# A decoder layer on eight cores: PSUM banks shared out 3/2/3 instead of 2/2/4, down projection by pairs of token tiles, output squares on VectorE

## The chip, the cores and the metric

The kernel runs on the 8 cores of one Trainium2 chip. Each core computes one batch element of the layer alone; nothing is sent between cores, and the time of a run is that of the slowest core, in microseconds (us). A core has five engines with a queue each: TensorE (PE; its weight loads are listed apart as PEld), VectorE (DVE), ScalarE (ACT), GpSimd (POOL) and SyncE (SP). Matmuls write to PSUM, of which a core has eight banks of 128 x 512 fp32 values.

## What is computed

```python
u = rmsnorm(x, g_pre)
proj = u @ w_in            # conv gates, conv input, q, 3 pairs of k/v, branch gates
mixed = concat(rmsnorm(short_conv(...)), rmsnorm(nsa(...)))
h = x + rmsnorm(mixed @ w_out, norm_mix_post)
# nsa: compressed, selected and windowed attention, 8 heads of 64, masked softmax, gated sum
hn = rmsnorm(h, norm_x_pre)            # cross attention, 4 heads of 256, 256 memory tokens
ox = softmax(hn @ w_q_x, k_mem) @ v_mem
h = h + rmsnorm(ox @ w_o_x, norm_x_post)
g, up = split(rmsnorm(h, norm_ffn_pre) @ w_gate_up)
h = h + rmsnorm((silu(g) * up) @ w_down, norm_ffn_post)
```

D_MODEL is 1024, the hidden width of the last part 2816, the sequence 4096 tokens. Matmuls are in bf16 with fp32 sums; norms and the residual are fp32.

## The kernel before

**Chunks and streams.** The 4096 tokens are worked in 8 chunks c of 512 tokens, each four token tiles tt of 128. For a chunk there are three lists of stages: attention (projections, compression, short convolution, then the branches `cmp`, `win` and `slc`), cross (output projection `out` with i=0, cross attention, output projection `out` with i=1) and FFN (`gu` gate and up, `down`, `fin`). Each stage has a weight; `merged` lays the lists side by side in a common time and sorts them, and every engine walks through the one resulting list in that order. So cross(c) lies between the `slc` tiles of chunk c+1, and FFN(c) lies beside the projections, `cmp` and `win` of chunk c+2. Behind the attention of chunk 7 only FFN(6), cross(7) and FFN(7) are left: nothing lies beside them. Below, "the bare end" is this stretch.

**PSUM.** Three rings of banks: SC (2 banks, scores), O (2, attention sums), B (4, everything dense: `out`, `qx`, `xs`, `xv`, `gu`, `down` and the transposes of cross and FFN). A ring hands its banks out in turn; the first matmul into a bank waits for the event `bank_read` of the use before (`free_bank`).

**Attention tile.** One tile is a score matmul into SC (L627), an exponential by ACT from SC into a buffer P (L919), for tiles on the diagonal or window edge a mask by POOL (L1089 to L1097), and up to four value matmuls of 65 columns from P into O (L649). `branch` puts the value matmuls LOOK = 3 tiles behind the score.

**Output projection** (`pe_out`, L695). For each token tile two halves hf of 512 columns, 8 matmuls each, each half in its own B bank, handed out in four parts of 2 matmuls with attention tiles between them. When a half ends, ACT squares it and sums the row (`act_square`, L818, plus a read of the accumulator); POOL adds the two sums (L1073), scales (L1046) and takes the power -1/2 (L1047); DVE multiplies each half by this and by the gain (L1463) and adds it to the residual H (L1465), from `dve_post`. Only when both L1463 of a tile are done are its two banks free.

**Down projection** (`pe_down`, L760). For each half hf, six weight slots u of 512 KB (4 blocks of 128 rows, the last 2); each slot is used by all four token tiles, which hold the four B banks through the six slots. After hf=0 the stage `half` squares (ACT) and copies (DVE, L1498) the four banks; after hf=1 the stages `fin` do what follows `out`: squares, root, `dve_post`, store of H, load of the next chunk's H and gains by SP.

**Weights.** The ring WB has 5 slots. POOL issues the load for use n+5 at the place in its order where use n ends (`pool_reload`, L1042, from a bf16 copy in HBM), after a wait for PE.

Of the kernel before, what the change touches and what calls it, by code (L numbers as in the profile page):

```python
# [204 lines left out]
def ffn_stages(c):  # L205

    out = []

    def add(w, *stage):
        out.append((w, stage))  # L210

    for ct in range(22):
        for half in range(2):
            for part in range(4):
                add(0.5, "gu", c, ct, half, part)
    for hf in range(2):
        for u in range(6):
            for tt in range(4):
                add(1.0 if u < 5 else 0.5, "down", c, hf, u, tt)
        if hf == 0:  # L220
            add(2.0, "half", c)
    for tt in range(4):
        add(2.0, "fin", c, tt)
    add(0.0, "refill", c)
    return out
# [83 lines left out]
def lay_out(S, known):  # L309
# [49 lines left out]
    with es:  # L359
# [43 lines left out]
        SUMS = sb("SUMS", [128, 48], F32); RS = sb("RS", [128, 48], F32); POWER = sb("POWER", [128, 8], F32); CONVS = [sb("CONV%d" % i, [128, 20], F32) for i in range(2)]  # L403
        junk = sb("junk", [128, D], BF16)
# [664 lines left out]

        def pool_pair(col, *t):  # L1070
# [4 lines left out]
            if t[0:2] == ("out", 0):  # L1075
                CONV = CONVS[t[2] % 2]
                pool_root(1.0 / D, CONV[:, 8 + t[3]:9 + t[3]], col, *t)
            else:
                pool_root(1.0 / D, EPS, col, *t)

# [559 lines left out]
```

## Time and profile before

| | |
|---|---|
| runs shown | 3018.83, 3301.6 and 3336.71 us (median 3301.6) |
| the profiled execution | 3017.05 us, span of its slowest core 3016.0 us |
| PE, DVE, ACT, POOL busy | 2587.6, 1454.4, 1446.2, 789.6 us |
| chain that ended last | PE 66%, ACT 12%, DVE 7%, issue 6%, DMA 5%, POOL 3% |
| HBM read, written | 356.40 MB, 48.76 MB |

The profiled execution is one of the undisturbed kind, as is the run of 3018.83 us; the median of the three runs is that of two disturbed ones, some 10% longer. All sums below are made against the 3017 us. In the profile "busy" of PE counts a matmul from its start to its modelled end, so 512-column matmuls that follow each other every 0.22 us are each shown with 0.38 us.

### The profile page before, as it was taken

What the parts mean: (1) busy time and instruction counts of PE and PEld (TensorE: products, weight loads), DVE (VectorE), ACT (ScalarE), POOL (GpSimd) and SP (SyncE); (2) the same over time, 40 slices, a digit from 0 to 9 for tenths busy, and PEclk for the clock granted to TensorE, in tenths of its full rate; (3) what the DMA queues carried; (4) which work ended last, traced back from release to release, by engine and by line L of the source; (5) the groups of instructions that cost most, each with busy time, mean ns of one, the idle gap of its engine ahead of it and who ended that gap; (6) DMA issues with size and microseconds to landing.
All of it is one profiled execution on the core that took longest, in us unless ns stands there. A gap on an engine that the chain in (4) does not pass through costs nothing.

```text
span 3016.0 us, 50888 instructions; the slowest of 8 cores (2990.6 to 3016.0 us)
## 1 busy us (share of the span) xinstructions
PE 2587.6 (86%) x17285; PEld 1324.8 (44%) x17600; DVE 1454.4 (48%) x3185; ACT 1446.2 (48%) x3020; POOL 789.6 (26%) x1906
## 2 busy tenths in 40 slices
PE   3665898988899888998899888998889988899687
PEld 1343434434453354544544355543545434543333
DVE  5554555445655446544464534554346542343443
ACT  1251355136622684147822588236982259931321
POOL 2231142134312423133222422123122241112121
PEclk8767869998999899998999899998999979999899
DMA  8737838953253314523154321543115331135233
GB/s 156 145 67 184 200 72 180 245 151 133 84 184 116 112 64 141 177 93 119 57 181 145 112 79 50 193 133 112 64 43 175 112 119 57 43 102 171 91 133 132
DMA packets 113711, 371.39 MB, mean 123 GB/s; under 512 B 16688, under 2 KB 25392, under 8 KB 113328
## 3 DMA queue, kind: packets, MB, share of 16 engines
q0 software_dynamic: 73600, 261.51, 31.1%
q1 hardware_dynamic: 39856, 106.62, 10.2%
q8 instruction: 143, 2.34, 0.3%
q14 instruction: 112, 0.92, 0.1%
HBM read 356.40 MB, written 48.76 MB: 134 GB/s over the span
## 4 chain that ended last, share of the span: by engine, by line
PE 66%; ACT 12%; DVE 7%; issue 6%; DMA 5%; POOL 3%; SPq 1%; DVEq 0%; POOLq 0%; ACTq 0%; another core or an unknown queue 0%
PE psb L695 27%; PE psb L760 10%; PE pss L627 9%; ACT P L919 7%; PE pso L649 5%; ACT junk L818 3%; PE pss L588 3%; PE pso L588 3%; DMA WA<-wa 2%; PE pss L526 2%; PE pso L526 2%; DVE TH L1463 1%; PE psb L500 1%; POOL RS L1047 1%; POOL P L1093 1%
## 5 line engine op out<-in xcount | busy, mean ns | idle before, releaser
L919 ACT ACTIVATE P<-pss 128x512 bf16<-128x512 f32 (+1 forms) x1728 | 870.4, 530 | 374.1 <-PE pss L627 350.7
L695 PE MATMUL psb<-UTBF,WB 128*128 128x512 bf16 x3238 | 798.9, 385 | 30.8 <-DVE AT L1492 16.3
L695 PEld LDWEIGHTS psb<-UTBF,WB 128*128 128x128 bf16 x3328 | 313.7, 99 | 357.8 <-DVE AT L1492 18.8
L627 PE MATMUL pss<-QS,KE 128*128 128x512 bf16 (+3 forms) x1063 | 395.7, 376 | 77.2 <-ACT P L919 63.6
L649 PEld LDWEIGHTS pso<-VV,P 128*128 128x128 bf16 x4224 | 274.2, 99 | 190.0 <-POOL P L1093 17.8
L760 PE MATMUL psb<-WB,AT 128*128 128x512 bf16 x1354 | 352.9, 392 | 5.2 <-issue 2.7
L649 PE MATMUL pso<-VV,P 128*128 128x65 bf16 x4224 | 321.2, 196 | 22.6 <-POOL P L1093 9.3
L1042 POOL DMA_DIRECT2D WB<-kept_b x322 | 182.1, 566 | 601.2 <-PE psb L695 462.4
L955 ACT ACTIVATE TH<-psb 128x512 f32<-128x512 f32 x176 | 104.7, 595 | 361.3 <-PE psb L695 360.5
L1093 POOL TENSOR_SCALAR_AFFINE_SELECT P<-P 128x128 bf16<-128x128 bf16 x512 | 165.0, 331 | 392.8 <-ACT P L919 385.2
L1463 DVE SCALAR_TENSOR_TENSOR TH<-psb,RS,gpost_s 128x512 f32<-128x512 f32 x160 | 119.5, 747 | 293.8 <-POOL RS L1047 273.3
L1488 DVE SCALAR_TENSOR_TENSOR TH<-TH,psb 128x512 f32<-128x512 f32 x176 | 120.5, 685 | 222.0 <-ACT TH L955 221.9
L627 PEld LDWEIGHTS pss<-QS,KE 128*128 128x128 bf16 x1152 | 113.9, 99 | 189.9 <-ACT P L919 121.4
L760 PEld LDWEIGHTS psb<-WB,AT 128*128 128x128 bf16 x1408 | 123.8, 100 | 137.9 <-issue 27.9
L627 PE MATMUL pss<-QS,KW 64*128 64x128 bf16 (+1 forms) x480 | 165.8, 349 | 21.3 <-ACT P L919 20.1
L818 ACT ACTIVATE junk<-psb 128x512 bf16<-128x512 f32 x192 | 114.7, 597 | 138.4 <-PE psb L760 70.6
L1492 DVE SCALAR_TENSOR_TENSOR AT<-psb,TH 128x512 bf16<-128x512 f32 x176 | 121.2, 689 | 94.0 <-PE psb L695 92.6
L1405 DVE RECIPROCAL den<-pso 128x4 f32<-128x4 f32 x128 | 22.9, 179 | 270.0 <-PE pso L649 269.6
L649 PE MATMUL pso<-VW,P 128*128 128x65 bf16 x1200 | 129.6, 212 | 24.4 <-POOL P L1093 20.9
L695 PE MATMUL psb<-WB,UTBF 128*128 128x512 bf16 x491 | 144.2, 388 | 4.5 <-DVE TH L1463 1.3
L1047 POOL TENSOR_TENSOR RS<-SUMS,POWER 128x1 f32<-128x1 f32 x226 | 131.5, 582 | 18.8
L1465 DVE TENSOR_TENSOR H<-H,TH 128x512 f32<-128x512 f32 x192 | 133.2, 694 | 6.6
(197 smaller groups left out, 3292.2 us busy)
## 6 DMA issues: line engine op xcount, KB each, us to landing
WB<-kept_b POOLq DMA_DIRECT2D x322, 512.0 KB, 3.9
WA<-kept_a POOLq DMA_DIRECT2D x90, 512.0 KB, 4.4
WB<-wb POOLq DMA_DIRECT2D x46, 512.0 KB, 8.5
kept_b<-WB SPq DMA_DIRECT2D x46, 512.0 KB, 8.5
XT<-x SPq DMA_DIRECT2D x32, 512.0 KB, 5.4
H<-x SPq DMA_DIRECT2D x32, 512.0 KB, 4.5
out<-H SPq DMA_DIRECT2D x32, 512.0 KB, 2.9
WA<-wa POOLq DMA_DIRECT2D x30, 512.0 KB, 9.7
```

What stands on the lines that cost most here:

```text
L588: ins = pe.matmul(ps[:, :], w3[:, k, (n % 2) * 128:(n % 2 + 1) * 128], UT[:, k, :], start=(k == 0), stop=(k == 7))
L627: ins = pe.matmul(ps[:, qs], lhsT, rhs, start=True, stop=True).then_inc(*ev.up("pe_score", "s", br, c, h, j))
L649: ins = pe.matmul(po[:, tt * n:(tt + 1) * n], pt[:, tt * 128:(tt + 1) * 128], v, start=(first and tt == lo), stop=(end and tt == hi - 1), ...
L695: ins = pe.matmul(ps[:, :], lhsT_of(k), rhs_of(k), start=(k == 0), stop=(k == 7), skip_group_check=True)
L760: ins = pe.matmul(ps[:, :], AT[:, 4 * u + k, tt * 128:(tt + 1) * 128], w3[:, k, :], start=(u == 0 and k == 0), stop=(u == 5 and k == nk - ...
L818: act.activation(out=junk[:, 0:n], in_=src, func=AF.Square, accum_out=SUMS[:, col:col + 1]).then_inc(*ev.up("act_square", "sumsq", *t))
L919: act.activation(out=pt[:, qs], in_=SC.of("s", br, c, h, j)[:, qs], func=AF.Exp, scale=0.125)._wait_ge(*ev.at("s", br, c, h, j)).then_inc( ...
L1042: pool.dma_start(out=buf[:, :], in_=kept_d[array][row]).then_inc(*ev.up("kept_w%s_slot%d" % (name, n % len(W[name].bufs)), "w", *use, by=16))
L1047: pool.tensor_tensor(RS[:, col:col + 1], SUMS[:, col:col + 1], POWER[:, 0:1], ALU.pow)._wait_ge(*ev.at("mean", *t)).then_inc(*ev.up("pool_ ...
L1093: ins = pool.affine_select(out=pt[:, d:d + 128], in_=pt[:, d:d + 128], pattern=[[1, 128]], compare_op=ALU.is_ge, fill=zero, base=0, channe ...
L1463: ins = dve.scalar_tensor_tensor(out=post[:, :], in0=src_of(hf), scalar=RS[:, col:col + 1], in1=gpost[:, hs], op0=ALU.mult, op1=ALU.mult)
L1465: dve.tensor_tensor(H[:, tt, hs], H[:, tt, hs], post[:, :], ALU.add)._wait_ge(*ev.at("post", i, c, tt, hf)).then_inc(*ev.up("dve_res", "re ...
```

## The change

1. SC gets a third bank, B loses its fourth. LOOK goes from 3 to 4, and P gets a fifth buffer.
2. `down` runs two token tiles at a time: pair 0 (tt 0, 1) through six slots, then pair 1 through the same six, so each slot is loaded twice for each half. `half` and `fin` follow each pair.
3. `out`: the squares of ACT are gone. DVE takes the statistics of each half (`bn_stats`), joins them (`bn_aggr`) and forms the mean square (a small SCALAR_TENSOR_TENSOR); POOL no longer adds two sums. `dve_post` of a tile moves from the end of its second half to part 1 of the next tile's first half (for tile 3: ahead of the first transpose).
4. A scratch tile (`wrk`) moves to memory of the attention phase.

```diff
-LOOK = 3
+LOOK = 4
...
+        for pair in range(2):
+            for u in range(6):
+                for tt in (2 * pair, 2 * pair + 1):
+                    add(1.0 if u < 5 else 0.5, "down", c, hf, u, tt)
+            if hf == 0:
+                add(1.0, "half", c, pair)
+            else:
+                add(2.0, "fin", c, 2 * pair)
+                add(2.0, "fin", c, 2 * pair + 1)
...
-        return [("B", ("down", a[0], a[1], a[2]))]
+        return [("B", ("down", a[0], a[1], a[2], a[3] // 2))]
...
-        SC = ring("SC", [psum("pss%d" % i) for i in range(2)])
+        SC = ring("SC", [psum("pss%d" % i) for i in range(3)])
         O = ring("O", [psum("pso%d" % i) for i in range(2)])
-        B = ring("B", [psum("psb%d" % i) for i in range(4)])
+        B = ring("B", [psum("psb%d" % i) for i in range(3)])
...
-        P = ring("P", [sb("P%d" % i, [128, CH], BF16) for i in range(4)])
+        P = ring("P", [sb("P%d" % i, [128, CH], BF16) for i in range(5)])
...
-        def act_out(i, c, tt, hf, part):
-            if part == 3:
-                act.wait_ge(*ev.at("mm", "out", i, c, tt, hf))
-                act_square(B.of("out", i, c, tt, hf)[:, :], 512, 20 + 8 * i + 2 * tt + hf, "out", i, c, tt, hf)
...
+        def pool_out(i, c, tt):
...
+            t = ("out", i, c, tt)
+            pool.wait_ge(*ev.at("sumsq", *t))
+            pool_root(1.0, CONVS[c % 2][:, 8 + tt:9 + tt] if i == 0 else EPS, 20 + 8 * i + 2 * tt, *t)
...
         def dve_out(i, c, tt, hf, part):
-            if (hf, part) != (1, 3):
+
+            if part == 1 and hf == 0 and tt > 0:
+                dve_out_post(i, c, tt - 1)
+            if part < 3:
                 return
+            ps = B.of("out", i, c, tt, hf)
+            col = 20 + 8 * i + 2 * tt
+            stats = STATS[tt % 2]
+            dve.bn_stats(out=stats[:, hf, :], in_=ps[:, :])._wait_ge(*ev.at("mm", "out", i, c, tt, hf)).then_inc(*ev.up("dve_stats", "stats", i, c, tt, hf))
+            if hf == 1:
+                if moments:
+                    dve.wait_ge(*ev.at("sumsq", *moments[-1]))
+                moments.append(("out", i, c, tt))
+                dve.bn_aggr(out=MV[:, :], in_=stats[:, :, :])._wait_ge(*ev.at("stats", i, c, tt, 1)).then_inc(*ev.up("dve_stats", "moments", i, c, tt))
+                dve.scalar_tensor_tensor(out=SUMS[:, col:col + 1], in0=MV[:, 0:1], scalar=MV[:, 0:1], in1=MV[:, 1:2], op0=ALU.mult, op1=ALU.add)._wait_ge(
+                    *ev.at("moments", i, c, tt)).then_inc(*ev.up("dve_stats", "sumsq", "out", i, c, tt))
```

How the order moves at three places. First PE in the last `out` stage, i=1 of chunk 7, where nothing lies between the parts: the halves of tiles 0 to 2 of before, each 8 matmuls into one bank (psb is a bank of ring B, WB a weight slot, UTBF the input).

```order
L695 MATMUL psb2<-WB3,UTBF 128x512 x4
L695 MATMUL psb2<-WB4,UTBF 128x512 x4
L695 MATMUL psb3<-WB0,UTBF 128x512 x4
L695 MATMUL psb3<-WB1,UTBF 128x512 x4
L695 MATMUL psb0<-WB3,UTBF 128x512 x4
L695 MATMUL psb0<-WB4,UTBF 128x512 x4
L695 MATMUL psb1<-WB0,UTBF 128x512 x4
L695 MATMUL psb1<-WB1,UTBF 128x512 x4
L695 MATMUL psb2<-WB3,UTBF 128x512 x4
L695 MATMUL psb2<-WB4,UTBF 128x512 x4
```

The same place of the change, on PE.

```order
L696 MATMUL psb1<-WB2,UTBF 128x512 x4
L696 MATMUL psb1<-WB3,UTBF 128x512 x4
L696 MATMUL psb2<-WB4,UTBF 128x512 x4
L696 MATMUL psb2<-WB0,UTBF 128x512 x4
L696 MATMUL psb0<-WB2,UTBF 128x512 x4
L696 MATMUL psb0<-WB3,UTBF 128x512 x4
L696 MATMUL psb1<-WB4,UTBF 128x512 x4
L696 MATMUL psb1<-WB0,UTBF 128x512 x4
L696 MATMUL psb2<-WB2,UTBF 128x512 x4
L696 MATMUL psb2<-WB3,UTBF 128x512 x4
```

Before, the first bank of tile 0 (psb2) comes round with tile 2, two halves after tile 0 has ended; in the change (psb1) it comes round with the second half of tile 1, one half after. Second, DVE at this place, before: one token tile.

```order
L1463 SCALAR_TENSOR_TENSOR TH<-psb,RS,gpost_s 128x512
L1465 TENSOR_TENSOR H<-H,TH 128x512
L1463 SCALAR_TENSOR_TENSOR TH<-psb,RS,gpost_s 128x512
L1465 TENSOR_TENSOR H<-H,TH 128x512
```

And of the change, from the statistics of tile 0 to those of tile 1.

```order
L1473 BN_STATS STATS<-psb 128x6 x2
L1478 BN_AGGR MV<-STATS 128x2
L1479 SCALAR_TENSOR_TENSOR SUMS<-MV 128x1
L1460 SCALAR_TENSOR_TENSOR TH<-psb,RS,gpost_s 128x512
L1462 TENSOR_TENSOR H<-H,TH 128x512
L1460 SCALAR_TENSOR_TENSOR TH<-psb,RS,gpost_s 128x512
L1462 TENSOR_TENSOR H<-H,TH 128x512
L1473 BN_STATS STATS<-psb 128x6 x2
```

DVE has four new instructions for each token tile, all ahead of the post-norm that frees the banks. Third, PE in the second half of the last `down`, before: two of the six slots.

```order
L760 MATMUL psb2<-WB0,AT 128x512 x4
L760 MATMUL psb3<-WB0,AT 128x512 x4
L760 MATMUL psb0<-WB0,AT 128x512 x4
L760 MATMUL psb1<-WB0,AT 128x512 x4
L760 MATMUL psb2<-WB1,AT 128x512 x4
L760 MATMUL psb3<-WB1,AT 128x512 x4
```

And of the change, around the step from pair 0 to pair 1.

```order
L761 MATMUL psb1<-WB4,AT 128x512 x4
L761 MATMUL psb2<-WB4,AT 128x512 x4
L761 MATMUL psb1<-WB0,AT 128x512 x2
L761 MATMUL psb2<-WB0,AT 128x512 x2
L761 MATMUL psb0<-WB1,AT 128x512 x4
L761 MATMUL psb1<-WB1,AT 128x512 x4
```

A slot now serves 8 matmuls instead of 16, and psb1, which holds tile 0 until its post-norm, is asked for again by tile 3 four matmuls after pair 0 ends.

## Rows read from the trace of the kernel before

**Rows 1.** The page: span, and busy time of each engine
```profile
span 3016.0 us, 50888 instructions; the slowest of 8 cores (2990.6 to 3016.0 us)
PE 2587.6 (86%) x17285; PEld 1324.8 (44%) x17600; DVE 1454.4 (48%) x3185; ACT 1446.2 (48%) x3020; POOL 789.6 (26%) x1906
```

**Rows 2.** Windows: slc(7), win(5), down(6), then out i=1 of chunks 1, 4, 6, 7
```profile
core 2: us, PE busy (x) PEld busy (x) DVE busy (x) ACT busy (x) POOL busy (x), PEclk, DMA share, GB/s
2475.40:2655.60 180.20, 154.60 (x1541) 89.56 (x1568) 60.37 (x117) 166.09 (x325) 31.56 (x86) 0.98 0.17 60
1665.90:1725.60 59.70, 52.16 (x320) 22.29 (x324) 27.15 (x83) 33.15 (x81) 28.93 (x82) 0.88 0.29 93
2735.50:2774.30 38.80, 38.32 (x175) 17.09 (x176) 3.54 (x6) 3.77 (x11) 6.33 (x12) 1.00 0.45 153
771.60:790.40 18.80, 18.59 (x136) 9.14 (x137) 8.87 (x17) 15.72 (x36) 4.84 (x15) 1.00 0.01 2
1824.60:1850.30 25.70, 23.75 (x204) 12.45 (x209) 10.17 (x17) 22.36 (x48) 4.86 (x15) 1.00 0.01 1
2596.90:2628.10 31.20, 27.61 (x253) 15.20 (x259) 10.16 (x17) 27.28 (x57) 4.58 (x15) 1.00 0.01 1
2854.20:2869.60 15.40, 13.83 (x63) 5.99 (x64) 6.72 (x10) 7.40 (x18) 3.88 (x11) 1.00 0.00 1
```

**Rows 3.** Waits over the whole span: us in total, times, longest us
```profile
PEld pss L627 <- ACT P L919: 195.5, 406, 3.0
```

**Rows 4.** Waits within slc(7), 2475 to 2656 us
```profile
PEld pss L627 <- ACT P L919: 29.9, 72, 1.4
ACT P L919 <- PE pss L627: 11.3, 51, 0.9
```

**Rows 5.** Waits within win(5), 1665.9 to 1725.6 us
```profile
PEld pss L627 <- ACT P L919: 9.0, 17, 2.6
PEld pso L649 <- POOL P L1093: 5.2, 9, 1.8
```

**Rows 6.** Timeline of ACT in slc(7): start, us, instruction, [idle before, releaser]
```profile
2534.34 4.91 ACT L919 ACTIVATE P<-pss 128x512 bf16<-128x512 f32 x9 [0.19 <-PE pss L627]
2539.43 0.60 ACT L919 ACTIVATE P<-pss 128x512 bf16<-128x512 f32 x1 [0.17 <-PE pss L627]
2540.19 0.60 ACT L919 ACTIVATE P<-pss 128x512 bf16<-128x512 f32 x1 [0.17 <-PE pss L627]
```

**Rows 7.** Timelines of ACT, POOL and DVE after tile 0 of out(1,4)
```profile
1830.60 0.60 ACT L818 ACTIVATE junk<-psb 128x512 bf16<-128x512 f32 x1
1831.43 0.19 POOL L1073 TENSOR_TENSOR SUMS<-SUMS 128x1 f32<-128x1 f32 x1 [13.49 <-ACT junk L818]
1831.79 0.19 POOL L1046 TENSOR_SCALAR SUMS<-SUMS 128x1 f32<-128x1 f32 x1 [0.16 <-POOL SUMS L1073]
1834.27 0.74 DVE L1463 SCALAR_TENSOR_TENSOR TH<-psb,RS,gpost_s 128x512 f32<-128x512 f32 x1
```

**Rows 8.** Groups by line and shape, whole span: busy us, mean ns of one
```profile
L818 ACT ACTIVATE junk<-psb 128x512 bf16<-128x512 f32 x192 | 114.7, 597 | 138.4 <-PE psb L760 70.6 <-PE psb L695 61.2 <-issue 0.9
L818 ACT ACTIVATION_READ_ACCUMULATOR junk<-psb 128x1 f32 x192 | 37.8, 197 | 0.0
L1498 DVE COPY UTBF<-psb 128x512 f32<-128x512 f32 x32 | 21.8, 689 | 51.0 <-ACT junk L818 49.2
L1406 DVE SCALAR_TENSOR_TENSOR wgt<-den,GT 128x4 f32<-128x4 f32 x192 | 35.3, 184 | 7.1 <-DVE den L1405 0.6
```

**Rows 9.** Timelines of PE and DVE in out(0,7), in the bare end
```profile
2798.72 1.89 PE L695 MATMUL psb<-WB,MTC 128*128 128x512 bf16 x4 [9.36 <-DVE TH L1463]
2796.52 0.75 DVE L1463 SCALAR_TENSOR_TENSOR TH<-psb,RS,gpost_s 128x512 f32<-128x512 f32 x1 [8.40 <-DMA gpost_s<-gpost]
```

**Rows 10.** POOL's reload instruction over the span; reload issues within down(6), last figure us to landing
```profile
L1042 POOL DMA_DIRECT2D WB<-kept_b x322 | 182.1, 566 | 601.2 <-PE psb L695 462.4 <-PE psb L760 80.8 <-ACT P L919 21.8
WB<-kept_b POOLq DMA_DIRECT2D x12, 512.0 KB, 3.6
```

**Rows 11.** Timeline of DVE at the end: first and last instruction of the four post-norms
```profile
3002.10 0.75 DVE L1463 SCALAR_TENSOR_TENSOR TH<-UTBF,RS,gpost_s 128x512 f32<-128x512 f32 x1 [18.02 <-POOL RS L1047]
...
3012.60 0.69 DVE L1465 TENSOR_TENSOR H<-H,TH 128x512 f32<-128x512 f32 x1
```

More of the change, by code:

```diff
@@ L216, in ffn_stages @@
     for hf in range(2):
[L217 to L223, printed above, removed]
+        for pair in range(2):
[7 more added lines that the diff above has]
+                add(2.0, "fin", c, 2 * pair + 1)
     add(0.0, "refill", c)
@@ L403, in lay_out @@
         SUMS = sb("SUMS", [128, 48], F32); RS = sb("RS", [128, 48], F32); POWER = sb("POWER", [128, 8], F32); CONVS = [sb("CONV%d" % i, [128, 20], F32) for i in range(2)]
-        junk = sb("junk", [128, D], BF16)
+        junk = sb("junk", [128, D], BF16); STATS = [sb("STATS%d" % i, [128, 2, 6], F32) for i in range(2)]; MV = sb("MV", [128, 2], F32)
         POSI = sb("POSI", [128, CH], I32)
@@ L426, in lay_out @@
             YATT = sb("YATT", [128, 4, 512], F32, st_a); IMP = sb("IMP", [128, 2, 4, 64], F32, st_a)
-            part = sb("part", [128, 4, 64], F32, st_a); imp2 = sb("imp2", [128, 4, 64], F32, st_a)
+            part = sb("part", [128, 4, 64], F32, st_a); imp2 = sb("imp2", [128, 4, 64], F32, st_a); wrk = sb("wrk", [128, 64], F32, st_a)
         pad = ExitStack()
@@ L757, in pe_down @@
                 pe.wait_ge(*ev.at("at", c, 4 * u + nk - 1))
-            w3 = v3(w_of("down", c, hf, u), 4, 512)
+            w3 = v3(w_of("down", c, hf, u, tt // 2), 4, 512)
             for k in range(nk):
@@ L955, in act_gu, with act_half @@
                 act.activation(out=TH[ct % 2][:, :], in_=B.of("gu", c, ct, 0)[:, :], func=AF.Tanh, scale=0.5).then_inc(*ev.up("act_gate", "th", c, ct))
-        def act_half(c):
-            for tt in range(4):
+        def act_half(c, pair):
+            for tt in (2 * pair, 2 * pair + 1):
                 act.wait_ge(*ev.at("mm", "down", c, 0, 5, tt))
@@ L996, in scalar_program @@
                     act_vx(*a)
-                elif stage == "out":
-                    act_out(*a)
                 elif stage == "qx":
@@ L1068, in pool_unit, with pool_fin @@
                 pool_root(1.0 / D, EPS, SUM_COL[kind] + tt, kind, c, tt)
-        def pool_pair(col, *t):
+        def pool_out(i, c, tt):
+            t = ("out", i, c, tt)
+            pool.wait_ge(*ev.at("sumsq", *t))
+            pool_root(1.0, CONVS[c % 2][:, 8 + tt:9 + tt] if i == 0 else EPS, 20 + 8 * i + 2 * tt, *t)
+        def pool_fin(c, tt):
+            col, t = 36 + 2 * tt, ("fin", c, tt)
             for hf in range(2):
@@ L1074, in pool_pair @@
             pool.wait_ge(*ev.at("both", *t))
[L1075 to L1079, printed above, removed]
+            pool_root(1.0 / D, EPS, col, *t)
         def pool_score(br, c, tile):
@@ L1126, in gpsimd_program @@
                 elif stage == "out" and a[3:] == [1, 3]:
-                    pool_pair(20 + 8 * a[0] + 2 * a[2], "out", *a[:3])
+                    pool_out(*a[:3])
                 elif stage == "fin":
-                    pool_pair(36 + 2 * a[1], "fin", *a)
+                    pool_fin(*a)
                 elif stage == "proj" and a == [0, "k1"]:
@@ L1447, in dve_pick @@
                 *ev.up("dve_pick", "picked", *t))
-        posts = []
+        posts, moments = [], []
         def dve_post(src_of, col, tt, i, c, *t):
@@ L1494, in dve_gu, with dve_half @@
                 ev.also("dve_gu", "at", c, ct)
-        def dve_half(c):
-            for tt in range(4):
+        def dve_half(c, pair):
+            for tt in (2 * pair, 2 * pair + 1):
                 dve.tensor_copy(ACC[:, tt, :], B.of("down", c, 0, tt)[:, :])._wait_ge(*ev.at("sumsq", "fin", c, tt, 0)).then_inc(*ev.up("dve_acc", "bank_read", "down", c, 0, tt))
@@ L1517, in vector_program @@
                 elif stage == "turn" and a[0] != "ox":
+                    if a[0] in ("x", "f") and a[2] == 0:
+                        dve_out_post(("x", "f").index(a[0]), a[1], 3)
                     dve_turn(*a)
```

2 lines of the change are left out of this document (1 added, 1 removed).

## The prediction

> **What bounds the kernel now.** Read first the page's busy times [rows 1]: PE is busy 86% of the span, ACT and DVE 48%. No other engine is near it over the whole, so the question is where PE waits and which of those waits the change touches. Then the windows by stage [rows 2]. With no attention beside it, down(6) needs 38.8 us for 176 matmuls: 0.22 us each, PE never waiting. In slc(7) ACT sums to 166.1 us of 180.2, so ACT is nearly the bound there; in win(5) nobody is, with POOL at 28.9 and ACT at 33.2 of 59.7 us. The waits name the pair that matters: score matmuls wait at their weight load for an exponential to clear a score bank, 195.5 us in 406 waits over the span [rows 3]; 29.9 us of it in slc(7) [rows 4], 9.0 in win(5) [rows 5]. This is what a third score bank can reach. The timeline of ACT shows the two paces of `slc` [rows 6]. Tiles with no dense work between them: nine exponentials in 4.91 us, (4.91 - 0.60) / 8 = 0.54 us each, ACT back to back. Tiles with a part of two dense matmuls: 0.76 us apart, with ACT idle 0.17 us each time; there PE sets the pace. A bare tile then costs PE about 0.76 - 2 x 0.22 = 0.32 us, below ACT's 0.54, so most of PE's wait in bare tiles is ACT's own pace and no bank buys it back.
>
> **The change part by part.**
>
> *Third score bank, LOOK 4, fifth P (gain).* In slc(7), PE's own work is about 256 tiles x 0.33 + 208 dense matmuls of cross(6) x 0.22 + some 10 us of transposes and small matmuls = 140 us; ACT's is at most 166.1. So between nothing and 180.2 - 166.1 = 14 us can be had without ACT getting lighter. Score waits there are 29.9 us, about 20 of them inherent by the above (some 100 bare tiles at 0.54 - 0.33). I take 9 us. Scaled over chunks by how much of `slc` is bare (it shrinks with the tiles, 256 in chunk 7 to 64 in chunk 1) I take 9 + 8 + 7 + 6 + 3 + 2 = 35 us; bounds 15 and 70. In `win` the waits are 9.0 for a score bank and 5.2 for a mask [rows 5]; POOL and ACT serve the masks in bursts, and four `fin` roots stand together in POOL ahead of the last masks. One more tile of look-ahead, and `fin` in two pairs, each address this: I take 4 of 14 us per chunk, eight chunks, 30 us (bounds 10 and 70).
>
> *Squares off ACT (gain inside the last term).* 128 of the 192 squares go, 128 x (0.597 + 0.197) = 102 us of ACT [rows 8]. 16 of them, 12.7 us, lie in slc(7), but at tiles where PE sets the pace (0.76 us against ACT's 0.60 plus a square every fourth part, 0.2 us per tile). So they only make the 9 us attainable and are not counted again.
>
> *Statistics on DVE (length of the chain).* Before, from the start of the square at 1830.60 to the end of the second L1463 at 1835.01 is 4.4 us, of which ACT and POOL's sum take 1.2 (to 1831.79) [rows 7]. No row shows `bn_stats`. Nearest: DVE's copy of a 128x512 PSUM bank, 0.69 us, and small instructions of 0.18 us [rows 8]. The chain gets 0.69 + 2 x 0.18 + a start gap of 0.15 = 1.2 us for 1.2 us. Bounds: 0.5 us shorter (if the first statistics cost no more than a small instruction), 0.7 longer (two passes). DVE gains 128 x 0.69 + 128 x 0.18 = 111 us of work at 48% busy; behind it on DVE wait only head ends of attention, with two O banks of cover. The pages have a word on this too: the Trainium skill (VectorE: DVE Perf Modes, "Why PSUM operands drop a tier") caps a VectorE operation on fp32 PSUM at one element per cycle; by that the statistics cost what the copy row shows, and the sum stays.
>
> *Three dense banks in `out` (loss, the main one).* Both banks of tile tt are free 0.2 + 4.4 = 4.6 us after its second half ends. Before, two more halves ran meanwhile; now the second half of tile tt+1 asks for the first bank after one. A half takes 18.8 / 8 = 2.35 us in out(1,1), 3.2 in out(1,4), 3.9 in out(1,6), 1.9 in out(1,7) [rows 2]. New wait per reuse: 4.6 less that, so 2.25, 1.4, 0.7 and 2.7 us, all on PE, and every score behind it waits too. Chunks between lie between; over chunks 0 to 6 the mean is 1.4. Three reuses per stage, the last half covered by the transposed norm's work laid ahead of it: 2.5 x 14 stages x 1.4 = 49 us. out(1,7): 3 x 2.7 less the 1.6 it waits now, 6.5. out(0,7) now stands 9.36 us because the gain vector lands late, at 2796.52, behind the four `fin` [rows 9]; two `fin` instead of four bring that load forward 5.6 us, about what the three new waits cost: 0. Sum 56 us, bounds 25 (half hidden) and 95 (2.0 us at every reuse).
> A rule speaks against this edit: the Trainium skill (Perfetto Trace Analysis, Matmul Optimizations, and "Consistent bubbles" under Optimization Strategy) asks that dense groups rotate over banks and says that a gap that repeats can mean too few PSUM buffers; by it the 4.6 us chain shows as one gap per half, which is this term, while the score side gains from the same rule.
>
> *`xs`/`xv` and transposes on three banks.* Reuse distance falls from four stages to three; DVE's or ACT's release takes 1 to 2 us. I take 1 us per chunk, 8 us (0 to 20).
>
> *Down by pairs.* In the bare end (c = 6, 7) tile 3 asks for tile 0's bank 0.9 us after pair 0 ends, and it is free 4.2 us after: 3.3 us wait, plus two of 0.6 behind the split `half`, less the 0.5 that stands there now: 4 x 2 = 8 us. For c < 6 some 6 us of attention lie between: 0. At the very end two post-norms follow the last matmul instead of four: they take 11.2 us for four [rows 11], so 5.6 us are saved.
>
> *Reloads.* 96 more loads of 512 KB. POOL: 96 x 0.57 = 54 us of issue [rows 10], at 26% busy, ahead of masks in `win` (12 per chunk, 7 us of 59.7 where POOL has 31 free): inside the 30 us. Each slot needs a landing every 8 x 0.22 = 1.75 us instead of 3.5; down(6) moves 153 GB/s at a DMA share of 0.45 [rows 2], so twice that is a share of 0.9: just enough. A landing takes 3.6 us [rows 10] and four slots are ahead, 7.0 us. I take 3 us; if transfers do not overlap, 48 slots x (3.6 - 1.75) = 89 us.
>
> **Sum** against the 3017 us of the profiled execution: -35 - 30 - 5.6 + 56 + 8 + 8 + 3 = +4, so **3021 us**, no change. (The median of the runs shown, 3301.6 us, is that of disturbed ones; a disturbed run of the change would be longer in the same way.) For ACT I expect 1345 us busy, for DVE 1565, for POOL 830, HBM read 407 MB.
>
> **Rivals.**
> - *A, attention wins.* The 195.5 us of score waits are mostly latency, not ACT's pace, and the bank waits in `out` fall where PE would have waited for ACT anyway. For: ACT idles in many small pieces [rows 4, 6]. Against: bare tiles run back to back. Gain 115, out term 30: 3017 - 115 - 6 + 30 + 19 = 2945 us.
> - *B, nothing is gained in attention.* ACT's pace and POOL's bursts stay, losses as above: 3017 - 15 - 6 + 75 = 3071 us. For: 166.1 of 180.2 [rows 2]. This is the edit that "doesn't do what it says".
> - *C, slower by one mechanism.* Each `out` reuse keeps PE waiting the full 2.7 us also beside attention, because scores held back by the wait leave ACT empty afterwards and the next half starts late: 48 x 2.7 = 130 us in place of 56: 3095 us. It decides from 2.1 us per reuse on (+60 us). A wait of this kind can also drop PE's clock: in win(5) it is 0.88 on average, between the levels 1.2 and 2.4 GHz [rows 2]. [...]
> - *D, weights late* in the bare end: 3017 + 4 + 89 = 3110 us. For: share 0.9. Against: four slots of cover.
>
> **Chances.** Forecast (2975 to 3065) 0.58; A 0.17; B 0.12; C 0.09; D 0.04. Range with A and most of B and C: 2945 to 3090 us. A measurement of this kernel tells about 2%, 60 us, from no change. Faster by more than that: A and the edge of the forecast, 0.17; slower: C, D and nearly half of B, 0.18; within: 0.65.
>
> **What would show it.** PE waiting for L1460 before `out` matmuls, some 40 times for 1 to 3 us (now a few); PEld waits for exponentials falling from 195.5 to 110 to 140 us; win(5) near 56 us, slc(7) within 5 us of 180; down(6) near 43 us with DMA share 0.8 or more. It is wrong if the score waits fall below 80 us (A), stay above 170 (B), if `bn_stats` is far from 0.69 us, or if PE waits for WB in `down` (D).

## The result, and the profile after

Five executions of the changed kernel have a median of 3116.3 us (3070.0 to 3186.8); in some executions of most kernels the cores of a die were granted a lower clock and took some per cent longer, and all ratios, intervals, rows and times of experiments below are of the others. The ratio to the kernel before is 1.020, interval 1.015 to 1.026. That is some 61 us on 3017. It is longer, where no change (3021 us) was forecast; even its shortest, 3070.0, is 49 us above the forecast.

The rows here are from a later execution of the same kernel (3080.6 us, slowest core 7, run `r_after_again` below). The page, beside [rows 1]:

```profile
span 3079.5 us, 51202 instructions; the slowest of 8 cores (3044.6 to 3079.5 us)
PE 2618.3 (85%) x17600; PEld 1323.4 (43%) x17600; DVE 1567.6 (51%) x3441; ACT 1338.8 (43%) x2764; POOL 820.8 (27%) x1938
HBM read 406.73 MB, written 48.76 MB: 148 GB/s over the span
```

Busy times and traffic came as forecast (1345, 1565, 830 us and 407 MB). What they do for PE is elsewhere. The waits over the span (us in total, times, longest us), beside [rows 3]:

```profile
PEld psb L696 <- DVE TH L1460: 141.2, 53, 8.3
PE psb L696 <- DVE TH L1460: 124.7, 49, 7.9
PEld pss L628 <- ACT P L920: 95.0, 222, 1.8
PEld pso L650 <- POOL P L1090: 45.4, 80, 3.1
PEld psb L696 <- DVE AT L1505: 29.6, 5, 6.8
```

The score waits fell from 195.5 to 95.0 us: more than forecast. But `out` matmuls (L696) now wait 49 times, 124.7 us, for the post-norm's instruction (L1460) to clear a dense bank, where the kernel before had 7 such waits, 17.3 us. The last row is the wait for a bank of the gate and up stage (L1505); it was 18.8 us before. The windows of the same stages, beside [rows 2] (same order and columns: us, PE, PEld, DVE, ACT, POOL busy, PEclk, DMA share, GB/s):

```profile
2510.00:2684.40 174.40, 155.08 (x1571) 88.46 (x1569) 74.25 (x150) 150.36 (x293) 30.03 (x78) 0.98 0.21 61
1709.80:1765.90 56.10, 52.41 (x333) 22.80 (x333) 26.83 (x83) 31.10 (x77) 32.76 (x90) 0.91 0.56 177
2764.00:2810.80 46.80, 40.23 (x178) 17.25 (x176) 9.16 (x14) 4.13 (x12) 15.07 (x29) 0.96 0.82 269
789.00:817.80 28.80, 20.16 (x134) 9.53 (x134) 16.17 (x31) 11.57 (x22) 4.05 (x12) 0.94 0.00 1
1869.10:1900.00 30.90, 25.51 (x208) 13.24 (x209) 16.06 (x30) 18.86 (x35) 4.09 (x12) 0.94 0.00 1
2628.00:2659.30 31.30, 27.97 (x258) 14.78 (x259) 16.05 (x30) 24.19 (x45) 4.04 (x12) 1.00 0.01 1
2900.60:2928.40 27.80, 18.14 (x64) 7.00 (x64) 14.96 (x26) 5.28 (x8) 2.96 (x8) 0.85 0.00 1
```

In slc(7) the score waits at the weight load are less than half of [rows 4]:

```profile
PEld pss L628 <- ACT P L920: 12.9, 30, 1.1
```

slc(7) is 5.8 us shorter and win(5) 3.6 (9 and 4 were forecast); `out` with i = 1 went from 18.8 to 28.8 us in chunk 1, 25.7 to 30.9 in chunk 4, 15.4 to 27.8 in chunk 7. Note the clock: 1.00 in all four windows before, now 0.94, 0.94, 1.00 and 0.85. PE's timeline in the last of them, out(1,7):

```profile
2900.65 5.35 PE L696 MATMUL psb<-WB,UTBF 128*128 128x512 bf16 x24
2908.95 5.31 PE L696 MATMUL psb<-WB,UTBF 128*128 128x512 bf16 x16 [2.94 <-DVE TH L1460]
2916.70 5.29 PE L696 MATMUL psb<-WB,UTBF 128*128 128x512 bf16 x16 [2.43 <-DVE TH L1460]
2926.27 2.57 PE L696 MATMUL psb<-WB,UTBF 128*128 128x512 bf16 x7 [4.29 <-DVE TH L1460]
```

24 matmuls take 5.35 us, 0.22 each; behind each of the next two waits 16 take 5.3 us, 0.33 each. The granted clock of that second stretch shows why (columns as above: us, PE, PEld, DVE, ACT, POOL busy, PEclk, DMA share, GB/s):

```profile
2908.90:2914.40 5.50, 5.31 (x16) 1.92 (x16) 2.43 (x5) 1.15 (x2) 0.74 (x2) 0.69 0.00 0
```

0.69 is a mix of the levels 2.4 and 1.2 GHz: after standing idle 2.9 us PE works part of the next stretch at the lower one. So each of these two waits costs about 1.7 us more than itself (16 x 0.11).

What one reuse waits for, in out(1,4), on DVE (compare [rows 7]):

```profile
1874.90 0.70 DVE L1473 BATCH_NORM_STATS2 STATS<-psb 128x6 f32<-128x512 f32 x1 [2.26 <-PE psb L696]
1875.63 0.21 DVE L1478 BATCH_NORM_AGGREGATE MV<-STATS 128x2 f32<-128x12 f32 x1
1875.87 0.22 DVE L1479 SCALAR_TENSOR_TENSOR SUMS<-MV 128x1 f32<-128x1 f32 x1
1877.34 0.75 DVE L1460 SCALAR_TENSOR_TENSOR TH<-psb,RS,gpost_s 128x512 f32<-128x512 f32 x1 [1.24 <-POOL RS L1041]
...
1878.73 0.74 DVE L1460 SCALAR_TENSOR_TENSOR TH<-psb,RS,gpost_s 128x512 f32<-128x512 f32 x1
```

and on PE, whose next half starts at 1879.53, when the second L1460 has ended:

```profile
1877.13 0.59 PE L696 MATMUL psb<-WB,UTBF 128*128 128x512 bf16 x2
1879.53 0.60 PE L696 MATMUL psb<-WB,UTBF 128*128 128x512 bf16 x2 [1.47 <-DVE TH L1460]
```

From the last statistics to the end of the second L1460 is 4.57 us (4.4 before), and the wait of 1.47 us is the 1.4 forecast for chunk 4. This chain was sized well. The third reuse of the same stage was not. DVE again:

```profile
1890.87 0.22 DVE L1479 SCALAR_TENSOR_TENSOR SUMS<-MV 128x1 f32<-128x1 f32 x1
1893.01 0.75 DVE L1243 TENSOR_SCALAR UB<-H,RS 128x1024 bf16<-128x1024 f32 x1 [1.92 <-POOL RS L1041]
1893.68 0.75 DVE L1460 SCALAR_TENSOR_TENSOR TH<-psb,RS,gpost_s 128x512 f32<-128x512 f32 x1
```

The first norm unit (L1243, for tile 0 of the next stage) stands ahead of the post-norm of tile 2 in DVE's order, and DVE waits for that unit's root while PE waits for the bank:

```profile
1895.87 0.85 PE L696 MATMUL psb<-WB,UTBF 128*128 128x512 bf16 x2 [2.25 <-DVE TH L1460]
```

Here the lower clock shows too: two matmuls take 0.85 us, against 0.60 behind the wait of 1.47 us above. And the first reuse of out(0,2) waits for something else again, the gain vector:

```profile
1060.21 0.22 DVE L1479 SCALAR_TENSOR_TENSOR SUMS<-MV 128x1 f32<-128x1 f32 x1
1064.33 0.75 DVE L1460 SCALAR_TENSOR_TENSOR TH<-psb,RS,gpost_s 128x512 f32<-128x512 f32 x1 [3.90 <-DMA gpost_s<-gpost]
```

So it is in seven of the eight chunks, 30.6 us, as the group of that instruction says (busy us, mean ns; idle before it, and what ended it):

```profile
L1460 DVE SCALAR_TENSOR_TENSOR TH<-psb,RS,gpost_s 128x512 f32<-128x512 f32 x160 | 119.3, 745 | 63.8 <-POOL RS L1041 33.2 <-DMA gpost_s<-gpost 30.6
```

### The profile page after: what moved, and what is told of

Read it like the earlier page. It is cut to its first block, busy times and chain, and to the rows that moved or that the text cites. A ratio compares the mean times of both kernels' runs of the same rounds, so it can differ in the third digit from the quotient of the medians.

```text
span 3115.2 us, 51202 instructions; the slowest of 8 cores (3036.7 to 3115.2 us)
## 1 busy us (share of the span) xinstructions
PE 2659.8 (85%) x17600; PEld 1333.9 (43%) x17600; DVE 1569.5 (50%) x3441; ACT 1340.7 (43%) x2764; POOL 821.6 (26%) x1938
## 4 chain that ended last, share of the span: by engine, by line
PE 62%; DVE 12%; ACT 8%; DMA 7%; issue 7%; POOL 4%; SPq 1%; DVEq 0%; POOLq 0%; ACTq 0%
PE psb L696 26%; PE psb L761 10%; PE pss L628 8%; ACT P L920 5%; PE pso L650 5%; DVE TH L1460 4%; PE pss L589 3%; PE pso L589 3%; DMA gpost_s<-gpost 2%; POOL RS L1041 2%; DMA WA<-wa 2%; PE pss L527 2%; ACT junk L819 2%; PE pso L527 2%; DVE STATS L1473 1%
## 5 line engine op out<-in xcount | busy, mean ns | idle before, releaser
L920 ACT ACTIVATE P<-pss 128x512 bf16<-128x512 f32 (+1 forms) x1728 | 847.9, 558 | 498.4 <-PE pss L628 485.7
L696 PE MATMUL psb<-UTBF,WB 128*128 128x512 bf16 x3328 | 837.5, 394 | 40.8 <-DVE AT L1505 27.2
L696 PEld LDWEIGHTS psb<-UTBF,WB 128*128 128x128 bf16 x3328 | 320.6, 101 | 393.9 <-issue 86.5
L628 PE MATMUL pss<-QS,KE 128*128 128x512 bf16 (+3 forms) x1152 | 428.7, 381 | 30.6 <-ACT P L920 25.2
L1036 POOL DMA_DIRECT2D WB<-kept_b x418 | 235.1, 563 | 703.2 <-PE psb L696 505.8
L761 PE MATMUL psb<-WB,AT 128*128 128x512 bf16 x1408 | 374.1, 401 | 10.2 <-DVE TH L1460 7.5
L696 PE MATMUL psb<-WB,UTBF 128*128 128x512 bf16 x512 | 156.3, 403 | 48.3 <-DVE TH L1460 47.8
L1505 DVE SCALAR_TENSOR_TENSOR AT<-psb,TH 128x512 bf16<-128x512 f32 x176 | 121.2, 689 | 104.4 <-PE psb L696 103.2
L1473 DVE BATCH_NORM_STATS2 STATS<-psb 128x6 f32<-128x512 f32 x128 | 88.8, 695 | 148.3 <-PE psb L696 148.0
L696 PE MATMUL psb<-WB,MTC 128*128 128x512 bf16 x256 | 92.4, 462 | 79.2 <-DVE TH L1460 71.3
L628 PE MATMUL pss<-QS,KW 64*128 64x128 bf16 (+1 forms) x480 | 155.1, 330 | 3.7 <-ACT P L920 2.2
L1460 DVE SCALAR_TENSOR_TENSOR TH<-psb,RS,gpost_s 128x512 f32<-128x512 f32 x160 | 119.2, 745 | 64.2 <-POOL RS L1041 33.2
L1041 POOL TENSOR_TENSOR RS<-SUMS,POWER 128x1 f32<-128x1 f32 x226 | 129.7, 574 | 18.8
```

The lines of the kernel that those rows point to most:

```text
L628: ins = pe.matmul(ps[:, qs], lhsT, rhs, start=True, stop=True).then_inc(*ev.up("pe_score", "s", br, c, h, j))
L696: ins = pe.matmul(ps[:, :], lhsT_of(k), rhs_of(k), start=(k == 0), stop=(k == 7), skip_group_check=True)
L761: ins = pe.matmul(ps[:, :], AT[:, 4 * u + k, tt * 128:(tt + 1) * 128], w3[:, k, :], start=(u == 0 and k == 0), stop=(u == 5 and k == nk - ...
L920: act.activation(out=pt[:, qs], in_=SC.of("s", br, c, h, j)[:, qs], func=AF.Exp, scale=0.125)._wait_ge(*ev.at("s", br, c, h, j)).then_inc( ...
L1036: pool.dma_start(out=buf[:, :], in_=kept_d[array][row]).then_inc(*ev.up("kept_w%s_slot%d" % (name, n % len(W[name].bufs)), "w", *use, by=16))
L1041: pool.tensor_tensor(RS[:, col:col + 1], SUMS[:, col:col + 1], POWER[:, 0:1], ALU.pow)._wait_ge(*ev.at("mean", *t)).then_inc(*ev.up("pool_ ...
```

## The experiments

Theory 1: the PSUM banks decide. The dense side pays for the lost bank at every reuse in `out`, and this is more than the third score bank gives. Theory 2: the statistics on DVE, or the norm half a row later, cost the time. Unless it is said otherwise, an edit is shown against the changed kernel; "..." stands for lines left out. First the banks put back one side at a time, and the rest put back with the banks kept.

**Two score banks, three dense banks (e1).**

```diff
-LOOK = 4
+LOOK = 3
...
-        SC = ring("SC", [psum("pss%d" % i) for i in range(3)])
+        SC = ring("SC", [psum("pss%d" % i) for i in range(2)])
...
-        P = ring("P", [sb("P%d" % i, [128, CH], BF16) for i in range(5)])
+        P = ring("P", [sb("P%d" % i, [128, CH], BF16) for i in range(4)])
```

> The changed kernel with the score side put back as it was before (two score banks, look-ahead 3, four P buffers) and the dense side left at three banks; one PSUM bank is then unused. Theory 1 (the dense bank that `out` lost costs about 110 us, the third score bank gives about 90 us back, the rest of the change is small): near 3165 us, PE waits for exponentials back near 195 us, waits for L1460 as in the changed kernel, 48 of 1 to 5 us. Theory 2 (the statistics on DVE and the norm half a row later cost the time, the banks little either way): near 3080 us, as the changed kernel. If the score bank gives nothing: 3080 too, but with exponential waits near 195 us.

3123.4 us, ratio 1.035 (1.030 to 1.040): midway between the 3165 and the 3080 us of the two theories, so each side of the banks is worth less than theory 1 put on it. **Two score banks, four dense banks (e2)**, as the one above with this:

```diff
-        B = ring("B", [psum("psb%d" % i) for i in range(3)])
+        B = ring("B", [psum("psb%d" % i) for i in range(4)])
```

> The changed kernel with the banks as before (two score, four dense, look-ahead 3, four P buffers); what is left of the change is the statistics on DVE with the norm half a row later, and down in two pairs. Theory 1 (banks decide): 3020 to 3035 us, the same as before, with PE waits for L1460 under 30 us in all. Theory 2 (statistics on DVE and the later norm cost the time): 3060 us or more. A gain of over 20 us (below 3000) would say that the squares were a load on ACT that mattered by itself.

3027.9 us, ratio 1.0027 (1.0012 to 1.0042). These two differ in one dense bank alone: 1.0354 - 1.0027 = 3.3%, 99 us. The waits of the two on their slowest cores (first e1, then e2):

```profile
PE psb L696 <- DVE TH L1460: 94.0, 44, 4.8
PEld pss L628 <- ACT P L920: 154.6, 357, 1.8
```

```profile
PE psb L696 <- DVE TH L1460: 15.4, 11, 4.2
PEld pss L628 <- ACT P L920: 151.5, 345, 1.8
```

The score side is the same in both. Theory 1 holds; theory 2, as the whole cause, falls with 1.0027. The score bank with the longer look-ahead is worth 1.035 - 1.020 = 1.5%, some 45 us (by the two intervals 20 to 70), where I expected twice that.

**Squares back on ACT, norm back in its own row, banks 3/2/3 (e3).**

```diff
+                act_square(B.of("out", i, c, tt, hf)[:, :], 512, 20 + 8 * i + 2 * tt + hf, "out", i, c, tt, hf)
...
-            if part == 1 and hf == 0 and tt > 0:
-                dve_out_post(i, c, tt - 1)
```

> The changed kernel with the squares of `out` given back to ACT and the post-norm back at the end of its own row; banks stay 3/2/3, look-ahead 4, down in pairs. Theory 1 (each reuse of a bank in `out` waits for the chain square - root - two post instructions, whoever does the squares): within 25 us of the changed kernel (3055 to 3105), about 48 waits for the post instruction of 1 to 5 us; score waits some 20 us more than in the changed kernel, since ACT has 102 us more to do. Theory 2 (statistics on DVE cost the time): 3030 us or less.

Ratio 1.0073 (1.0044 to 1.0102), 3035.5 to 3046.6 us: under the 3055 that I expected at least. So the third part of the change costs something too, 1.3% or about 40 us (by the intervals 15 to 65), beside three dense banks. The next runs split it. The changed kernel on the same chip:

> The changed kernel once more, on the chip of the next three: 3065 to 3095 us, ratio to the kernel before 1.015 to 1.025, so that what the others differ by is read against it and not across chips. In the two stages `out` 110 to 125 us of stall per core, of it 95 to 105 at reuses.

3080.6 and 3064.4 us, two runs, no interval. The stall in the two stages `out` is 130 us, 121 of it at reuses: more than expected. **The norm unit behind the post-norm of tile 2 (e5):**

```diff
                 add(0.5, "out", i, c, tt, hf, part)
-        if tt >= 2:
-            add(1.0, "unit", kind, c, tt - 2)
+                if tt == 3 and (hf, part) == (0, 1):
+                    add(1.0, "unit", kind, c, 0)
+    add(1.0, "unit", kind, c, 1)
```

> The changed kernel with only the order of the stages inside `out` changed: the first norm `unit` stands behind the post-norm of token tile 2 instead of ahead of it, the second behind the last half. Theory 3 (in the changed kernel DVE waits at `unit` 0 for ACT's square of H and POOL's root, and the post-norm of tile 2, which frees two banks, stands behind it): the third reuse of every `out` stage falls from 2.5 us to 1 to 1.5 us on average, some 18 us over the 16 stages, and with the clock 25 us: 3050 to 3065 us. Rival (the extra time against the kernel with ACT's squares, some 35 us, is DVE's 111 us of statistics itself): no change, within 8 us of the changed kernel.

3041.8 and 3042.6 us, ratio 1.0065 (1.0041 to 1.0089): a larger gain than the 3050 us that I expected at most, with the third reuses down from 42 to 22 us in all. DVE at the end of out(1,4), where the root is now waited for with no unit ahead:

```profile
1865.60 0.22 DVE L1480 SCALAR_TENSOR_TENSOR SUMS<-MV 128x1 f32<-128x1 f32 x1
1867.05 0.75 DVE L1461 SCALAR_TENSOR_TENSOR TH<-psb,RS,gpost_s 128x512 f32<-128x512 f32 x1 [1.22 <-POOL RS L1042]
...
1869.83 0.75 DVE L1244 TENSOR_SCALAR UB<-H,RS 128x1024 bf16<-128x1024 f32 x1
```

1.45 us from L1480 to the post-norm, against 2.81 us above with the unit between. **DVE's statistics with each post-norm in its own row:**

```diff
-            if part == 1 and hf == 0 and tt > 0:
-                dve_out_post(i, c, tt - 1)
...
+                dve_out_post(i, c, tt)
```

> The changed kernel with the statistics on DVE but each post-norm back at the end of its own row, directly behind its statistics and ahead of the next half's. It lies between the changed kernel (late norm, DVE's statistics, 3072 us) and the one with ACT's squares and the norm in its own row (3038 to 3046 us). If the later place of the norm is the cost (the first norm unit ahead of it, as moving the unit showed): 3038 to 3050 us. If DVE's statistics are the cost: 3055 to 3072 us, with longer first and second reuses.

Ratio 1.0068 (1.0044 to 1.0093). As far as can be told, the order of the unit and the post-norm is the whole of the 40 us: with the post-norm ahead of the unit, DVE's statistics (1.0068, 1.0065) and ACT's squares (1.0073) give the same time. So 102 us less on ACT bought no time here. It does move stall: with DVE's statistics (the unit moved) the scores wait some 12 us less than with ACT's squares, and the bank reuses in `out` some 9 us more.

**Look-ahead 3 with three score banks** (`LOOK = 3` alone):

> The changed kernel with three score banks but the look-ahead put back to 3 tiles (five P buffers stay). Theory 1 (the third bank takes away the waits for exponentials, the look-ahead only covers the value side): score waits stay near 65 us in `slc`, value waits grow by 10 to 30 us: 3085 to 3110 us. Rival (the look-ahead is what gave the gain): score plus value waits back near those of the kernel with two score banks, 3125 us.

Ratio 1.0226 (1.0202 to 1.0250), 3087 to 3095 us, against 1.020. The score waits stay low and the waits for masks rise, from 45.4 us (80 times) in the changed kernel to 74.0 here:

```profile
PEld pss L628 <- ACT P L920: 75.1, 165, 1.8
PEld pso L650 <- POOL P L1090: 74.0, 124, 2.6
```

The time itself moved too little to be told from none. **Down in pairs alone on the kernel before:**

> The kernel before with down alone done two token tiles at a time (weights of down loaded twice; banks 2/2/4, squares on ACT, look-ahead 3). Prediction's own terms for it: +8 us in the bare end for banks, +3 for the reloads, -5.6 for two post-norms at the end: 3018 to 3032 us. Weights late would show as PE waits for WB in down of the bare end and 40 us or more. If it is above 3030 us, the pairs carry a part of the 8 us that the kernel with DVE's statistics and pairs (banks 2/2/4) was longer; if it is at 3015 to 3022, the statistics carry them.

3015.6 us, ratio 0.9986 (0.9952 to 1.0020), under the range: free at worst. So statistics with the later norm cost 0.4% with four dense banks (1.0027 against 0.9986), at the edge of what can be told.

**A kernel that hands the bank on early.** If the hold time of a bank is the cause, freeing it by a copy must take it away with the banks still 3/2/3.

```diff
+                if tt >= 2:
+                    act.wait_ge(*ev.at("post", i, c, tt - 2, hf))
+                act.activation(out=CP[2 * (tt % 2) + hf], in_=B.of("out", i, c, tt, hf)[:, :], func=AF.Copy).then_inc(
+                    *ev.up("act_copy", "bank_read", "out", i, c, tt, hf))
```

> The changed kernel, but ACT copies each half of `out` from PSUM to an SBUF buffer (four buffers of 128x512 fp32 in memory that is free in both `out` stages); the copy frees the bank, and the statistics and the post-norm on DVE read the SBUF copy. Banks stay 3/2/3, look-ahead 4. Theory 1: the 54 waits in `out` go (121 us of stall in the two out stages falls under 25 us), ACT gets 128 copies of about 0.6 us back (ACT busy near 1420 us) and the score gain stays within 20 us: 2965 us (2935 to 2990), faster than both kernels. Rival (the score gain came from the ACT time that the squares left): score waits go back up by 50 us or more, 3020 us. Theory 2 (the DVE chain costs the time): the stall moves to the transposes of x and f, 3050 us or more.

2982.3 us, ratio 0.987 (0.984 to 0.990): the stall in `out` fell to 10 us. But that in the transposes of x and f rose from 42 to 68 us (the copy stands in the chain ahead of the statistics), a part of what theory 2 had said. **Two readers:** ACT squares in PSUM, DVE copies behind it, the root runs beside the second copy. The edit, against the kernel before:

```diff
-            if (hf, part) != (1, 3):
+            if part < 3:
                 return
+            dve.wait_ge(*ev.at("sumsq", "out", i, c, tt, hf))
+            dve.tensor_copy(CP[2 * (tt % 2) + hf], B.of("out", i, c, tt, hf)[:, :])._wait_ge(*ev.at("mm", "out", i, c, tt, hf)).then_inc(*ev.up("dve_copy", "bank_read", "out", i, c, tt, hf))
...
```

> ACT squares each half of `out` in PSUM as before the change, DVE copies it to SBUF behind the square, and that copy frees the bank; the post-norm reads the SBUF copy at the end of its own row. Banks 3/2/3, look-ahead 4, down in two pairs. Theory 1 (the bank's hold time decides, here about 0.2 + 0.8 + 0.7 = 1.7 us, under the half's 1.9 to 3.9): `out` stall under 20 us as with the copy by ACT. The chain into the transposes of x and f loses the 0.7 us of statistics, so their stall falls from 67 us (with ACT's copy) towards 45; ACT does 26 us more than with the copies, DVE about the same: 2970 us (2955 to 2990). Rival (ACT's time decides, the squares are dearer than the copies): 2990 to 3005 us with score waits up by 15 us or more.

2954.1 us, a single run, just under the range. The same kernel again:

> ACT's squares in PSUM and DVE's copy to SBUF that frees the bank, banks 3/2/3, once more with more rounds, since one undisturbed run is no interval: 2945 to 2965 us, ratio to the kernel before 0.975 to 0.982.

2950.5 us, ratio **0.975 (0.973 to 0.978)**, faster than both kernels. From the kernel with ACT's squares at 3/2/3 (1.0073) it differs in DVE's copy alone, which is so worth 3.2%. PE and DVE in out(1,7), core 4:

```profile
2786.00 8.81 PE L698 MATMUL psb<-WB,UTBF 128*128 128x512 bf16 x40
2795.57 3.63 PE L698 MATMUL psb<-WB,UTBF 128*128 128x512 bf16 x16 [0.77 <-DVE QX L1476]
2799.94 1.90 PE L698 MATMUL psb<-WB,UTBF 128*128 128x512 bf16 x8 [0.74 <-DVE QX L1476]
```

```profile
2788.84 0.69 DVE L1476 COPY QX<-psb 128x512 f32<-128x512 f32 x1 [3.97 <-ACT junk L821]
2790.57 0.69 DVE L1476 COPY QX<-psb 128x512 f32<-128x512 f32 x1 [1.03 <-ACT junk L821]
2792.04 0.75 DVE L1466 SCALAR_TENSOR_TENSOR TH<-QX,RS,gpost_s 128x512 f32<-128x512 f32 x1 [0.79 <-POOL RS L1050]
```

The waits of 2.4 to 4.3 us are down to two of 0.8, 16 matmuls take 3.63 us again (2.4 GHz), and the post-norm follows the copy by 1.5 us. Some 10 of the 12 us of stall that are left at reuses are in `out` with i = 0, where tile 0's post-norm waits for the gain vector and stands in DVE's queue ahead of tile 1's copies. No run loads that vector earlier. **The same with banks 2/2/4:**

> The same kernel (ACT's squares, DVE's copy frees the bank) with banks 2/2/4, look-ahead 3 and four P buffers. It tells what the third score bank with one more tile of look-ahead is worth once no wait in `out` holds scores back. Theory 1 (54 us of score waits in `slc`, 10 us in `win`, and none of it given back): 3010 to 3025 us, 55 to 70 us over the 3/2/3 one. Rival (the copies are the gain, the score bank little, as it was worth 45 us beside the waits in `out`): 2995 us or less.

Ratio 0.9957 (0.9937 to 0.9977). Giving a dense bank to the scores, with the longer look-ahead, is now worth 0.9957 - 0.9751 = 2.1%, 62 us, net of what three dense banks still cost in other stages. With ACT's squares and the long hold the same exchange costs 1.0073 - 0.9986 = 0.9%. And the copy by itself, with banks 2/2/4, gives 0.9986 - 0.9957 = 0.3%, within the intervals: early hand-over and exchange of banks are worth little or less than nothing alone, and 0.9986 - 0.9751 = 2.35% together.

## Why the prediction was wrong, step by step

The stall of PE by stage, worked out from the trace as each matmul's start less the one before it and that one's length at the granted clock; us, mean over the six cores of each kernel with every matmul recorded. The second line is the stall at the first matmul of the fourth, sixth and eighth half of each stage, the 48 reuses that three banks make; with four banks the reuses lie at the fifth and seventh half, 15 us before and 16 in e2. The last line is what matmuls lost by running below 2.4 GHz.

| | before | 2/2/4 (e2) | 2/2/3 (e1) | changed | unit moved (e5) | two readers |
|---|---|---|---|---|---|---|
| both `out` stages | 24 | 27 | 107 | 130 | 107 | 22 |
| of it at halves 4, 6 and 8 | 1 | 0 | 98 | 121 | 97 | 12 |
| scores, slc | 139 | 120 | 121 | 66 | 67 | 74 |
| scores, win | 73 | 63 | 63 | 52 | 51 | 53 |
| gu | 27 | 27 | 40 | 40 | 40 | 40 |
| xv | 8 | 8 | 18 | 19 | 19 | 18 |
| down | 13 | 18 | 24 | 22 | 21 | 21 |
| lost to a lower clock | 133 | 146 | 169 | 160 | 146 | 128 |

- **Attention (-35, -30): right in kind, short in time.** Score stall fell 73 us in `slc` and 21 in `win`. The estimate that some 20 of 29.9 us in slc(7) are ACT's own pace was too careful: 12.9 are left. Some 19 us of the `slc` part came without a bank, with the squares gone from ACT (pairs alone left it at 139), and pairs alone took `win` from 73 to 64, as the prediction had said of `fin` in two pairs. The gain in time is smaller, 45 us in the pair of kernels (e1, changed) that differs in score bank and look-ahead. There the score stall fell by 66 us, and 23 us came back at the reuses in `out` (98 to 121). The sum had the two terms as if each stood alone.
- **Statistics on DVE (chain 1.2 for 1.2 us): right.** 0.696 us for `bn_stats`, 0.21 and 0.22 for the two small ones; chain 4.57 us. By the Trainium skill (VectorE: DVE Perf Modes, "Why PSUM operands drop a tier") an fp32 operand in PSUM keeps a VectorE instruction at its basic rate. The trace agrees in that `bn_stats` took as long as a copy of such a bank (0.688 us); read from SBUF in the kernel with ACT's copy the same statistics took 0.687 us, so here the source did not matter.
- **Three dense banks in `out` (+56): this step failed.** The prediction counted 2.5 reuses a stage at 1.4 us in chunks 0 to 6, the third half covered by the norm work laid ahead. Measured is 130 - 24 = 106 us of stall, from all 48 reuses, 2.5 us each (121 us). By its parts: chunks 0 to 6 cost 94 us more where 49 were forecast (42 reuses at 2.3 us), out(1,7) 9 for 6.5, out(0,7) 4 for nothing. Four things make the excess.
  1. The laid-ahead work does not cover the third reuse but delays it, since the unit stands in DVE's queue ahead of the post-norm that frees the bank: third reuses 42 us in all, 22 with the unit moved.
  2. The first reuse with i = 0 waits for the gain vector's load: on core 7 it is 6.4, 5.0, 4.6, 5.1, 3.4 and 5.4 us in chunks 1 to 6, against 2.5 to 1.3 with i = 1. [rows 9] showed that wait for chunk 7, and it was not asked of the others. With two score banks (e1) these reuses are 2.6 to 1.9 us, so most of this part appears only with the third score bank and the look-ahead; why stays open, and no run moves the load.
  3. From e1 to the changed kernel the first reuses grew from 35 to 48 us, the third ones from 34 to 42 and the second ones hardly (29 to 30): these are the 23 us above. That scores which wait less leave less time between two uses of a bank would explain the third ones; no run shows it by itself.
  4. The plain reuses, first and second with i = 1, were near in chunks 1, 4 and 7 (on core 7 2.5 for 2.25; 1.64 and 1.74 for 1.4; 3.10 and 2.60 for 2.7) and short in chunk 6 (1.3 and 1.0 for 0.7).

  In out(0,7) the offset was nearly right. On core 7 waits of 6.4, 2.9 and 4.6 us took the place of one of 9.9, and the first post-norm starts 12.1 us after the stage's first matmul instead of 17.8, about the 5.6 us forecast; the stage's first half waits 8.0 us for 5.0.
- **The clock: only named beside rival C, not in the sum.** 27 us more lost (133 to 160), and it grows where the waits are: in `slc` of chunks 2 to 4 (20.5 to 33.1 us together) and in the bare end (11.2 to 22.5). By the Trainium skill (TensorE: Matmul & The Clock Gate, "A second HAM failure mode") short idles between groups that cycle over banks make the clock fall and rise; the trace agrees, 0.69 granted behind a wait of 2.94 us.
- **`gu`, the gate and up stage: no term at all.** +13 us on three banks; `xs` and `xv` +8 forecast, +8 measured (-3 and +11), and the transposes of x and f in the same term +5 (37 to 42); down by pairs and reloads +11 forecast, +9 measured, down(6) 46.8 us where 43 was expected, of it 3.9 on a bank and 2.3 on a weight slot. At a DMA share of 0.82 rival D did not come.
- **The end: right.** -5.6 forecast; two post-norms follow the last root, 5.6 us from 3071.17 to 3076.81, as against 11.2 in [rows 11].

In time, going from the kernel before over e2 and e1 to the changed one, statistics and pairs cost 8 us, the lost dense bank 99, and the score side gives 45 back. The forecast had 56 + 8 for the dense bank and 65 for the score side: some 35 us of the miss lie at the dense bank, some 20 at the scores.

Of the rivals, C was the nearest: 2.5 us per reuse where it decides from 2.1 and says 2.7. Its stated mechanism (scores held back leave ACT empty and the half starts late) was tested by no run; what the runs show to lengthen the reuses is DVE's order, the gain vector's load and the third score bank with its look-ahead. A was near on the score waits, which fell by 100 us where it has 115, and wrong on `out`.

## What to carry to other kernels

A ring of buffers costs nothing only while a buffer's whole hold time, from the last write to the last reader, is shorter than the work between two uses; write that down for each reuse, with what stands in the reader's queue ahead of the instruction that frees it, also the one not of this stage. Where a long chain holds a bank, copy it out first (0.7 us here) and let the chain run on SBUF: then the bank can be given to the side that needs it, and both gains are had. And when a change adds waits to PE, ask what a lower clock takes behind them: 27 us beside 121 us of waits here.

## What was not expected of the hardware

- The same 16 matmuls took 3.63 us behind a wait of 0.77 us and 5.3 us behind one of 2.4 or 2.9 us: a bank wait cost up to 1.7 us more than it lasts.
- `bn_stats` of 128x512 fp32 took 0.696 us from PSUM and 0.687 from SBUF, as a plain copy (0.69): one pass gives mean and variance, and a sum of squares follows from them in 0.43 us more for both halves.
- Taking 102 us of squares off ACT (48% to 43% busy) changed the time of the kernel with three dense banks by nothing that can be told (1.0068 and 1.0065 against 1.0073).
